# First group of a split-precision SwiGLU by plain products, and weight sums spread over VectorE's order

## What was changed

In the first group, gate and up take four weight parts (A11, A12, A21, A22) and eight products without any sums: each chunk of each quarter is one accumulation of 24 matmuls in a bank of its own, in the order of FIRST_ORDER over six banks. B12 is written into T1's place, and T1 is made when the last product that reads B12 is done. VectorE makes the other token sums behind the last tile. From the second group on a stage has its seven products as before. ScalarE copies a stage's first product ahead of the weight part that it used to follow. VectorE's first three weight sums of a stage, once in a row, go one at a time; in a down stage they stand behind additions 12, 15 and 18, and the fourth behind 21 (before: 15 and 18). In the last stage the products of the last but one group are taken for four banks before those of the last group.

```diff
-        parts = [(kind, g, j) for kind, g in stages for j in range(4 if kind == "down" else 7)]
+        parts = [(kind, g, j) for kind, g in stages for j in range(4 if kind == "down" or g == 0 else 7)]
...
+        FIRST_ORDER = {"gate": [(0, 0, 0), (0, 0, 1), (0, 1, 0), (0, 1, 1), (1, 0, 0), (1, 0, 1), (1, 1, 0), (1, 1, 1)],
+                       "up": [(0, 1, 0), (0, 1, 1), (0, 0, 0), (0, 0, 1), (1, 1, 0), (1, 1, 1), (1, 0, 0), (1, 0, 1)]}
+        FIRST_BANKS = (0, 1, 5, 2, 3, 4)
...
-            def first_matrix():
-                for j in (0, 1):
-                    multiply(0, j, 0)
-                    multiply(0, j, 1)
-                pe_x1(pe, 2 * LAST)
-                pe_x1(pe, 2 * LAST + 1)
-                for c in range(2):
-                    for j in (2, 3, 4, 5):
-                        multiply(0, j, c)
-                multiply(0, 6, 0)
-                multiply(0, 6, 1)
+            def first_matrix(kind):
+                for idx, (m, h, c) in enumerate(FIRST_ORDER[kind]):
+                    no = 8 * (kind == "up") + idx
+                    pe.wait_ge(slot_lo, part_no[kind, 0, 2 * m + 1] + 1)
+                    if kind == "gate" and m == 0:
+                        pe.wait_ge(x1_lo, lows_before((3, 5, 7, TILES)[idx]))
+                    if no == 3:
+                        pe.wait_ge(added, 2 * TILES)
+                    if 6 <= no < 14:
+                        pe.wait_ge(silu_done, no - 6 + 1)
+                    elif no >= 14:
+                        pe.wait_ge(h_made, 2 * (no - 14) + 1)
+                    for f in range(2):
+                        x = ((B11, B12), (B21, B22))[f][h]
+                        e = part_no[kind, 0, 2 * m + f]
+                        for k in range(4):
+                            for a, b in PARTS:
+                                mm = pe.matmul(PS[FIRST_BANKS[no % 6]][:, 0:CW[c]], slot(e, a)[:, k, :],
+                                               x[:, b, k, CO[c]:CO[c] + CW[c]],
+                                               start=(f == 0 and k == 0 and (a, b) == PARTS[0]),
+                                               stop=(f == 1 and k == 3 and (a, b) == PARTS[-1]))
+                    mm.then_inc(product, 1)
+                    if no == 1:
+                        pe_x1(pe, 2 * LAST)
+                        pe_x1(pe, 2 * LAST + 1)
...
             def matrix(kind, g):
                 n, e = stage_no_of(kind, g), part_no[kind, g, 0]
+                behind = stages[stages.index((kind, g)) - 1][0] != "down"
+                put_p1(act, n, 0)
+                if behind:
+                    more(e - 1)
+                put_p1(act, n, 1)
                 more(e)
-                put_p1(act, n, 0)
-                put_p1(act, n, 1)
+                ahead = kind == "up" and g < GROUPS - 1 or kind == "gate" and g == GROUPS - 1
                 for j in range(1, 7):
-                    more(e + j)
+                    if j < 6 or not ahead:
+                        more(e + j)
...
+            def token_sums(c):
+                cols = slice(CO[c], CO[c] + CW[c])
+                lower, upper = yh[:, 0:4, :, cols], yh[:, 4:8, :, cols]
+                dve.tensor_tensor(T3_raw[:, :, cols], upper[:, :, 1], lower[:, :, 1], ALU.subtract).then_inc(t_sum, 1)
+                dve.wait_ge(t_sum, 3 * c + 1)
+                dve.tensor_tensor(T2_raw[:, :, cols], T3_raw[:, :, cols], lower[:, :, 0], ALU.add).then_inc(t_sum, 1)
+                dve.wait_ge(t_sum, 3 * c + 2)
+                dve.tensor_tensor(T4_raw[:, :, cols], upper[:, :, 0], T2_raw[:, :, cols], ALU.subtract).then_inc(t_sum, 1)
...
+            def first_group():
                 for c in range(2):
+                    token_sums(c)
+                for idx in range(8):
+                    first_hidden(idx)
+                    if idx == 3:
+                        weight_sum(dve, 2, 0)
+                        weight_sum(dve, 2, 1)
+                    if idx == 5:
+                        weight_sum(dve, 2, 2)
+                        dve.wait_ge(product, 14)
+                        for c in range(2):
+                            cols = slice(CO[c], CO[c] + CW[c])
+                            dve.tensor_tensor(T1_raw[:, :, cols], yh[:, 0:4, 1, cols], yh[:, 0:4, 0, cols], ALU.subtract)\
+                                .then_inc(t_sum, 1)
+                last_weight_sum(dve, 2)
...
                 result(dve, n, 2, 0)
                 result(dve, n, 2, 1)
+                if sums_here:
+                    weight_sum(dve, n + 1, 0)
                 if up:
                     hide(g, 2, 0)
                     hide(g, 2, 1)
+                if sums_here:
+                    weight_sum(dve, n + 1, 1)
+                    weight_sum(dve, n + 1, 2)
+                if up:
                     split_hidden(g, 2)
-                if sums_here:
-                    weight_sums(dve, n + 1)
...
-                    if m == 15:
-                        weight_sums(dve, 2 * g + 3)
-                    if m == 18:
+                    if m in (12, 15, 18):
+                        weight_sum(dve, 2 * g + 3, (m - 12) // 3)
+                    if m == 21:
                         last_weight_sum(dve, 2 * g + 3)
...
+            for u in range(2):
+                for t in range(2):
+                    group(t, 0, u)
+                    group(t, 1, u)
+            for t in range(2, TILES):
+                for half in range(2):
+                    group(t, half, 0)
+                    group(t, half, 1)
```

More of the change, by code:

```diff
@@ L1602, in stage_no_of @@
             return 2 * g + (kind == "up")
+        FIRST_ORDER = {"gate": [(0, 0, 0), (0, 0, 1), (0, 1, 0), (0, 1, 1), (1, 0, 0), (1, 0, 1), (1, 1, 0), (1, 1, 1)],
+                       "up": [(0, 1, 0), (0, 1, 1), (0, 0, 0), (0, 0, 1), (1, 1, 0), (1, 1, 1), (1, 0, 0), (1, 0, 1)]}
+        FIRST_BANKS = (0, 1, 5, 2, 3, 4)
         def product_no(n, j, c):
-            if n == 0 and 2 <= j < 6:
-                return 5 + 4 * c + j - 2
-            return 14 * n + 2 * j + c + 1
+            return 16 + 14 * (n - 2) + 2 * j + c + 1
         def combined_no(n, what, c):
-            order = dict(p16=0, p165=1, r1=2, r2=3, r3=8 + c) if n == 0 else \
-                dict(p16=c, p165=2 + 2 * c, r1=3 + 2 * c, r2=6 + c, r3=8 + c)
-            return 10 * n + order[what] + 1 + (4 * c if n == 0 and what != "r3" else 0)
+            order = dict(p16=c, p165=2 + 2 * c, r1=3 + 2 * c, r2=6 + c, r3=8 + c)
+            return 10 * (n - 2) + order[what] + 1
         def silu_no(g, q, c):
-            return 8 * g + (2 * c + q + 2 if g == 0 and q in (1, 2) else 2 * q + c + 1)
+            return 8 * g + 2 * q + c + 1
         def summed_no(n, j):
-            return {2: 3, 3: 2, 4: 4, 5: 5}[j] if n == 0 else 4 * n + 1 + {2: 3, 3: 2, 4: 1, 5: 4}[j]
+            return 4 * (n - 2) + {2: 3, 3: 2, 4: 1, 5: 4}[j]
         def load_out(sp, h):
@@ L1729, in lows_before, with pieces_of, piece_low @@
         def lows_before(t):
-            return 2 * t if t <= 4 else 14 + 4 * (t - 5)
-        def highs_before(t):
-            return 2 * t if t <= 4 else 11 + (t - 5)
+            return 2 * t if t <= 4 else 12 + 2 * (t - 5)
+        def pieces_of(t):
+            i = SWEEP2[t]
+            firsts = [(f, b, 0, first_half(i)) for f, b in ((0, B11), (1, B21)) if i < 4 or i == LAST]
+            seconds = [(f, b, 1, second_half(i)) for f, b in ((0, B12), (1, B22)) if i >= 4]
+            return sorted(firsts + seconds, key=lambda piece: piece[0])
+        def piece_low(eng, piece):
+            f, b, h, c = piece
+            eng.tensor_tensor(b[:, 1, :, c], yh[:, 4 * f:4 * f + 4, h, c], b[:, 0, :, c].bitcast(F32), ALU.subtract)\
+                .then_inc(x1_lo, 1)
         def dve_out(dve):
@@ L1772, in centre, with highs_of @@
                     .then_inc(nm["centred"], 1)
[L1774 to L1793, removed]
+            def highs_of(t):
+                for f, b, h, c in pieces_of(t):
+                    dve.wait_ge(nm["nput"], 2 * t + f + 1)
+                    dve.tensor_copy(b[:, 0, :, c], yh[:, 4 * f:4 * f + 4, h, c]).then_inc(x1_hi, 1)
             for i in LOW_BY_DVE[:2]:
@@ L1804, in dve_out @@
                 centre(t)
[L1805 to L1814, removed]
-        def pool_x1(pool):
[L1817 to L1836, removed]
@@ new lines, in dve_out, with lows, token_lows @@
+                if t:
+                    highs_of(t - 1)
+            highs_of(LAST)
+            dve.wait_ge(x1_hi, lows_before(TILES))
+            piece_low(dve, pieces_of(LAST)[1])
+        def pool_x1(pool):
+            def lows(t, n=4):
+                for s, piece in enumerate(pieces_of(t)[:n]):
+                    pool.wait_ge(x1_hi, lows_before(t) + s + 1)
+                    piece_low(pool, piece)
+            def token_lows(s):
+                b, b_raw, cols = token_sum(s)
+                if s < 6:
+                    pool.wait_ge(t_sum, 3 * (s // 3) + 3)
```

(184 more changed lines are left out.)

32 lines of the change are left out of this document (4 added, 28 removed).

## The computation

```python
def block_output(x, h_m, h_a, w_out, ln1_g, ln1_b, w_gate, w_up, w_down, ln2_g, ln2_b):
    mix = jnp.concatenate([h_m, h_a], axis=-1).astype(x.dtype)
    x = layer_norm(ALPHA * x + mix @ w_out, ln1_g, ln1_b)
    ff = (jax.nn.silu(x @ w_gate) * (x @ w_up)) @ w_down
    return layer_norm(ALPHA * x + ff, ln2_g, ln2_b)
```

## The kernel as it stood

| | |
|---|---|
| median of 3 runs | 1594.36 us (1591.87 to 1595.99) |
| the profiled execution, its own time | 1596.7 us |
| its span in the profile | 1595.0 us |
| busy: TensorE matmuls | 1507.1 us (94%) |
| busy: VectorE | 977.2 us (61%) |
| busy: GpSimd | 508.5 us (32%) |
| busy: ScalarE | 508.0 us (32%) |
| mean granted TensorE clock | 0.984 of full |

### Profiler output for the unedited kernel

How to read it: one execution, slowest core, us unless ns; L and a number is a source line. 1 busy time by engine, 2 the same in 40 slices (tenths; PEclk the granted TensorE clock), 3 DMA queues, 4 the chain that set the end, 5 groups by cost and what they waited for, 6 DMA issues and landing times.

```text
span 1595.0 us, 28886 instructions
## 1 busy us (share of the span) xinstructions
PE 1507.1 (94%) x11119; PEld 1389.7 (87%) x11119; DVE 977.2 (61%) x2058; ACT 508.0 (32%) x1153; POOL 508.5 (32%) x559
## 2 busy tenths in 40 slices
PE   7999999999999998899977999999999999999998
PEld 7986799999996765687767999999999999999986
DVE  2008599999965664563574665556655466555676
ACT  4336523222145564361452212212222221222310
POOL 3620256322110002443265332433333333333420
PEclk9999999999999999799988999999999999999999
DMA  6210231222316015533001101211012120120212
GB/s 186 71 45 17 66 101 40 73 86 81 103 46 257 28 28 140 149 127 109 27 14 40 54 27 53 68 38 55 28 54 67 29 65 27 54 65 29 81 70 79
DMA packets 102071, 110.73 MB, mean 69 GB/s; under 512 B 16650, under 2 KB 89486, under 8 KB 101938
## 3 DMA queue, kind: packets, MB, share of 16 engines
q1 hardware_dynamic: 101298, 106.80, 21.4%
q0 software_dynamic: 640, 2.10, 0.4%
HBM read 88.82 MB, written 19.95 MB: 68 GB/s over the span
## 4 chain that ended last, share of the span: by engine, by line
PE 46%; DVE 8%; issue 3%; POOL 1%; ACT 1%; DMA 0%; DVEq 0%; ACTq 0%
PE bank L2049 21%; PE bank L2085 12%; PE bank L1666 5%; PE bank L2344 3%; DVE hidden L2225 1%; DVE gate_up L2174 1%; DVE gate_up L2171 1%; DVE weight_sum L2170 1%; DVE hidden_split L2237 1%; DVE hidden_split L2233 1%; PE bank L1167 1%; PE bank L2335 0%; PE bank L1170 0%; POOL x_sums L1830 0%; ACT weight_split L1962 0%
## 5 line engine op out<-in xcount | busy, mean ns | idle before, releaser
L2049 PE MATMUL bank<-x_split,weight_split 128*128 128x272 f32 (+1 forms) x2112 | 270.8, 287 | 24.5 <-ACT product L2104 12.5
L2049 PEld LDWEIGHTS bank<-x_split,weight_split 128*128 128x128 f32 x2112 | 264.7, 190 | 27.2 <-issue 17.0
L1966 POOL TENSOR_TENSOR weight_split<-gate_up,weight_split 128x512 fp32r<-128x512 f32 x132 | 174.9, 1329 | 327.8 <-ACT weight_split L1962 327.2
L2631 PE MATMUL bank<-w_split,xT_split 128*128 128x256 f32 (+1 forms) x1950 | 247.7, 284 | 3.7 <-POOL w_split L2864 2.0
L2631 PEld LDWEIGHTS bank<-w_split,xT_split 128*128 128x128 f32 (+1 forms) x1950 | 234.3, 187 | 8.3 <-issue 3.8
L2085 PE MATMUL bank<-hidden_split,weight_split 128*128 128x352 f32 x1296 | 211.6, 323 | 10.9 <-DVE y_acc L2303 9.7
L2085 PEld LDWEIGHTS bank<-hidden_split,weight_split 128*128 128x128 f32 x1296 | 207.6, 188 | 13.3 <-issue 13.3
L2049 PE MATMUL bank<-x_sums,weight_split 128*128 128x272 f32 (+1 forms) x1584 | 204.2, 288 | 8.7 <-POOL weight_split L1966 8.7
L2049 PEld LDWEIGHTS bank<-x_sums,weight_split 128*128 128x128 f32 x1584 | 199.8, 192 | 9.2 <-POOL weight_split L1966 9.2
L1962 ACT ACTIVATE weight_split<-gate_up 128x512 fp32r<-128x512 f32 x132 | 82.1, 631 | 375.2 <-DVE gate_up L2174 130.4
L2969 DVE TENSOR_SCALAR_CACHE_REDUCE chosen<-scores,level 128x384 uint8<-128x384 f32 (+2 forms) x198 | 174.3, 943 | 1.2
(11 more groups left out here) (347 smaller groups left out, 2065.4 us busy)
## 6 DMA issues: line engine op xcount, KB each, us to landing
w_unit<-in_w_in_dram SPq DMA_DIRECT2D x15, 1024.0 KB, 5.6
gate_up<-in_w_gate_dram SPq DMA_DIRECT2D x22, 512.0 KB, 3.7
gate_up<-in_w_up_dram SPq DMA_DIRECT2D x22, 512.0 KB, 3.8
down_weight<-in_w_down_dram SPq DMA_DIRECT2D x36, 256.0 KB, 2.7
scratch_dram<-feature_stage SPq DMA_DIRECT2D x36, 176.0 KB, 1.8
scores<-in_x_prompt_dram SPq DMA_DIRECT2D x8, 512.0 KB, 4.6
out_dram<-stage SPq DMA_DIRECT2D x32, 128.0 KB, 1.7
out_weight<-in_w_out_dram SPq DMA_DIRECT2D x16, 256.0 KB, 6.2
```

The costliest lines, as they stand in the source:

```text
L1966: pool.tensor_tensor(slot(e, 1), part_source(e), slot(e, 0).bitcast(F32), ALU.subtract).then_inc(slot_lo, 1)
L2049: mm = pe.matmul(PS[BANK_OF[j] + c][:, 0:CW[c]], slot(e, a)[:, k, :], XPARTS[j][:, b, k, CO[c]:CO[c] + CW[c]], start=(j in BEGINS and k == ...
L2631: mm = pe.matmul(out, tokens, w[:, b, k, :], start=((k, a, b) == terms[0]), stop=((k, a, b) == terms[-1]))
```

## Measured

Run time went down by 2.8%.

The change took the kernel from 1594.12 to 1548.68 us (median of 4 runs, 1547.07 to 1550.38); the ratio is 0.9716, 95% interval 0.9699 to 0.9733. The profiled execution took 1547.07 us, its span 1545.1 us.

What follows compares the result with a forecast made beforehand. The prediction took TensorE to bound the kernel where the change acts. First group 13 us, the two later kinds of waits 22 us and last stage 3.5 us sum to 38.5 us, giving 1556 us, range 1546 to 1573.

Steps and rivals of the forecast that it cites:

- the first group: Output projection's end to second gate: 48 added matmuls cost 6 us, about 21 us of waits fall to 5; 13 us gained.
- the early sums of the up stages: Up stages: VectorE's sums come earlier and, with the copy put first, remove 11 waits for the copied product, 12.5 us.
- The waits for the copied first product: After the first group: 11 waits, 12.5 us, go as ScalarE's copy no longer queues behind a weight part awaiting VectorE's sums.
- The waits for the additions in the down stages: Down products: 8 waits, 9.7 us, go as single sums fit VectorE's slack; 22 us taken together with the copy's waits.
- The last stage: Last stage: four groups of ready products in front cover a 2.1 us wait and six matmuls in 2.72 us; 3.5 us gained.
- The way to the other side: First group's serial splits keep their waits, later waits change producer, 6 us of matmuls remain: 1600 us; unlikely, slower 0.04.

## Looking back

### Why the prediction was right, and which term was too small

The main cause: TensorE was the bound and stood idle behind VectorE's sums and the splits of VectorE, ScalarE and GpSimd; the change takes them out of its way. TensorE's order falls into three stretches that the change touches: the first group, the stages up to the last, and the last stage. They gave 43.2 us of the 45.4 us gained, and 40.0 us of that is idle time of TensorE that is gone (52.7 us before, 12.7 us after). The mechanism held. One term, the first group, was put too small, and one part of the reason given for another, the early sums of the up stages, was not needed.

**The first group.** The prediction counted 48 more matmuls at 6 us against 21 us of waits and put the gain at 13 us. The direction and the mechanism held; the size is the step that missed, by 3.4 us. Measured were 16.4 us, with a stretch of 56.5 us; with the first group changed alone it was 56.4 us. The prediction had let the first product start 4.4 us after the projection, for which it had no row; it started after 2.5 us, when GpSimd's split of the first two weight parts was done (803.90 to 806.39 us). The rest, 384 matmuls with waits, low clock and the last transposes, was put at 54 us and took 53.1 us (806.44 to 859.52). The remaining 0.5 us is rounding: its own start of the second gate, 869 us, stands for 13.5 us. TensorE's busy time in the stretch went from 51.77 to 52.00 us, although 48 matmuls were added; its idle time went from 21.1 to 4.5 us. The mean granted clock rose from 0.84 to 0.94 of full, and that paid for the added matmuls.

The prediction put those 21 us down to split weights and token sums. The wait list of the kernel before names weight parts split by GpSimd for 18.3 us, an addition of VectorE for 2.4 us and the copied first product for 0.4 us, and no token sum.

What a wait list names is only what came last. In the kernel before, the last tile's addition stood behind the token sums of the tile before and three weight sums; it started 7.7 us after the last projection matmuls had ended (810.59). VectorE's timeline of the kernel before:

```profile
813.30 1.75 DVE L2170 TENSOR_TENSOR y_acc<-gate_up 128x512 f32<-128x512 f32 x1
814.97 1.75 DVE L2171 TENSOR_TENSOR gate_up<-gate_up 128x512 f32<-128x512 f32 x1
816.82 1.58 DVE L2174 TENSOR_TENSOR gate_up<-y_acc,gate_up 128x512 f32<-128x512 f32 x1
818.32 0.67 DVE L1746 SCALAR_TENSOR_TENSOR x_tm<-x_tm,bank 128x512 f32<-128x512 f32 x1
```

The same addition after the change, 0.1 us behind the projection (803.93):

```profile
804.04 0.69 DVE L1754 SCALAR_TENSOR_TENSOR x_tm<-x_tm,bank 128x512 f32<-128x512 f32 x1 [2.50 <-PE bank L1665]
```

When in the old kernel only the first weight parts were split earlier, the first wait of 5.6 us went, a wait of 7.4 us came behind it, and the time stayed the same (ratio 0.9994): ScalarE's copy of the first product, which TensorE then waited for, stood behind the last tile's square root, and that behind this chain on VectorE. The next wait of the kernel before, 5.9 us, lay in GpSimd's own queue: it worked without a break from 824.30 to 831.19 us, on the low parts of token sums first and then on the weight parts. What the plain products gave, and what a new order of the queues under the old seven products would have given, was not separated.

**The waits for the copied first product.** The prediction said that the copy stood in ScalarE's queue behind weight parts that wait for VectorE's sums, and named the copy's new place and the earlier sums together as the remedy. The cause holds: with the copy and the up stages' sums both put back the kernel took 1562.31 us, 13.6 us more than the whole change. Of the remedy only the copy was needed: with those sums alone put back it took 1549.36 us, the time of the whole change, and with the copy alone put back 1553.88 us. So the place of the copy does it alone; the early sums by themselves leave 3.8 us in these stages.

**The waits for the additions in the down stages.** The prediction said that three sums in a row overrun VectorE's slack and one at a time does not. With the down stages' sums put back in a row the kernel took 1557.80 us, 9.1 us more than the whole change, and the waits grew from 0.2 to 1.2 us each, as it had said. The two kinds of waits together were put at 22 us and came to 23.0 us. The 22 us left out a ninth wait for an addition (1.2 us, named after another line) and counted a second time the wait of 0.4 us for the copy in the first group; 1.7 us of idle time stayed in these stages, and busy time fell by as much.

**The last stage.** Put at 3.5 us, measured 3.9 us: four groups of ready products, 7.3 us of TensorE's time (1480.52 to 1487.83), cover VectorE's last splits. Only the 2.1 us of the wait repeat: when the old last stage ran in the kernel with its first weight parts split earlier, the same six matmuls behind the same wait took 1.64 us instead of 2.72 us, at a granted clock of 1.00 (0.54 in the kernel before), and the stage 66.87 us. Against that execution the gain is 2.3 us, so some 1.6 us of the 3.9 us, and of the 3.5 us forecast, hang on whether the clock falls behind that wait.

```profile
1524.81 1.64 PE L2346 MATMUL bank<-weight_split_last,hidden_split_last 128*128 128x512 f32 x6 [2.08 <-DVE hidden_split_last L2239]
```

**The way to the other side.** The prediction held it unlikely, at 1600 us, that the first group would keep its waits and the later ones only move to another producer. The first group kept 4.5 us of them, and none moved: all waits of TensorE from the first group on add up to 6.2 us.

The sum was 38.5 us and the three stretches gave 43.2 us; 3.4 of the 4.7 us between them lie in the first group. The 2 us between that and the medians' 45.4 us were not traced; the time ahead of the first group alone varies by 6.5 us between the profiled executions. The measured 1548.68 us lies 2.7 us from the fast end of the stated range, 1546 to 1573 us.

### What to carry to other kernels

A saving in products that needs sums first can cost more than it saves while the engine that makes the sums is also the one that the last inputs must pass: here, plain products with the sums made behind them were 16.4 us faster with 48 more matmuls, though a better order of the old form was not tried. Short work that a bound engine waits for (a copy out of a bank) goes ahead of long work in a shared queue, and long work goes in pieces: one weight sum at a time left waits of 0.2 us where three in a row left 1.2 us. When a wait list names one engine, look at what the waiting engine needs next before you reorder that engine's queue: splitting the first two weight parts earlier took one wait of 5.6 us away and brought one of 7.4 us.

### What the runs showed of the hardware

TensorE had two levels of granted clock here, the full one (1.00) and half of it (0.50), which are 2.4 and 1.2 GHz. In the first group of the kernel before the clock was at 0.50 in four places, each during or behind a gap of TensorE of 5.6, 5.9, 3.9 and 2.8 us: 814 to 820, 828 to 833, 841.37 to 844 and 856 to 859 us. After the change there were two such places, behind gaps of 2.5 and 2.0 us (807.5 to 809.5 and 821 to 823 us), and from 825.00 to 859.50 us it was 1.00. That is why the 48 added matmuls cost no more than 0.2 us of busy time. A gap does not always have this price: behind the wait of 2.08 us in the old last stage the mean clock was 0.54 in one execution and 1.00 in another, and with waits of 1.2 us in the stages up to the last it stayed at 1.00. The Trainium skill, page "TensorE: Matmul & The Clock Gate", section "Part 1: The HAM clock gate", says that the array falls to its lower clock when it has been idle, and the trace agrees in that every fall came with a gap.

VectorE's operation on 128 x 512 float32 operands took 0.69 us while GpSimd was idle (807.31 us in the kernel before) and 1.75 us at 813.30 us, while GpSimd worked without a break. So the three weight sums ahead of the last tile cost 5.0 us (813.30 to 818.32); by an estimate from the 0.69 us they would take about 2 us alone. The price can also fall on GpSimd: at 823.02 us two of its operations of this size took 4.46 us while VectorE's kept their 0.69 us, and 2.50 us at 829.88 us, with VectorE idle. The Trainium skill, page "SBUF — State Buffer", section "SBUF: two separate sides", says that VectorE and GpSimd share a pair of ports that one instruction holds to its end; the longer times of the one beside the other agree with it, though no run here takes GpSimd away.
